# Layer seams of an eight-core encoder trunk: activations turned by DMA transposes instead of TensorE

## What was changed

The transposes of the three seams leave TensorE. SyncE issues, behind each tile's store of x and the next load (for tile 15 ahead of its store), a DMA transpose of `h` into `A3`, and VectorE applies scale and shift in place to `A3`, sixteen operations per tile. ScalarE has no part in it any more. The tiles 13, 14 and 15 are taken at ticks 4, 6 and 8 instead of 1, 3 and 4, and an odd layer's projection leaves the last token group (tg 3) of its first two feature chunks behind the other six pairs. The transposes ahead of layer 0 stay on TensorE.

```diff
-CARRIED = {1: 13, 3: 14, 4: 15}
+CARRIED = {4: 13, 6: 14, 8: 15}
...
-def fc_units(fc):
-    return [(k, tg) for tg in range(4) for k in ("u", "g")]
+ODD_PAIRS = [(fc, tg) for tgs in ((0, 1, 2), (3,)) for fc in (0, 1) for tg in tgs] + [(fc, tg) for fc in range(2, 16) for tg in range(4)]
+ODD_UNITS = [(fc, kind, tg) for fc, tg in ODD_PAIRS for kind in ("u", "g")]
...
 # TensorE, out_stage
-                    if l + 1 < DEPTH and u in TURNED:
-                        transposes(l, TURNED[u])
...
 # ScalarE, out_stage
-                    if l + 1 < DEPTH:
-                        if u in TURNED:
-                            transposed(l, TURNED[u])
...
 # VectorE
+            def modulated(n, t):
+                dve.wait_ge(ld_turn[t % 3], (n, t))
+                dve.wait_ge(dve_done, ("cols", n + 1))
+                for kc in range(16):
+                    h = A3[:, kc, t * 128:(t + 1) * 128]
+                    e.tensor_scalar(h, h, mc(1)[:, kc:kc + 1], mc(0)[:, kc:kc + 1], ALU.mult, ALU.add
+                                    ).then_inc(dve_done.h, dve_done.up(("hT", n, t)))
...
                     if l + 1 < DEPTH and u in TURNED:
-                        transposed(l, TURNED[u])
+                        modulated(l, TURNED[u])
...
 # SyncE, out_stage
                 for t in order:
+                    if t == 15 and l + 1 < DEPTH:
+                        turn(l, 15)
                     sp.wait_ge(dve_done, ("s1", l, t))
                     e.dma_start(out=X[l][t * 128:(t + 1) * 128, :], in_=Fs(3 + t % 3)).then_inc(st_x[t % 3].h, st_x[t % 3].up((l, t), 16))
...
                         load_x(l, t2 + 3)
+                    if t < 15 and l + 1 < DEPTH:
+                        turn(l, t)
+
+            def turn(n, t):
+
+                sp.wait_ge(dve_done, ("h", n, t))
+                e.dma_start_transpose(out=A3[:, :, t * 128:(t + 1) * 128], in_=hrow(n, t)).then_inc(ld_turn[t % 3].h, ld_turn[t % 3].up((n, t), 16))
```

More of the change, by code:

```diff
@@ L475, in program @@
         ld_ug = [sema("ld_ug%d" % i) for i in range(2)]
+        ld_turn = [sema("ld_turn%d" % i) for i in range(3)]
         banks = Banks(tables, semas)
@@ L501, in hrow, with wait_turned @@
             return (HB[0], HB[1], H(14), H(15))[t % 4] if n < 0 else (HB[0], HB[1], H(15))[t % 3]
+        def wait_turned(eng, n, t):
+            if n < 0:
+                eng.wait_ge(mm, ("tr", n, t, 1))
+            else:
+                eng.wait_ge(ld_turn[t % 3], (n, t))
         def on_dve(key, part):
@@ L537, in transposes @@
                     ins.then_inc(mm.h, mm.up(("tr", n, t, q)))
-            def carried(n, tick):
-                if n >= 0 and tick in CARRIED:
-                    transposes(n, CARRIED[tick])
             def out_stage(l):
@@ L612, in lowrank_units @@
                 for t, name in units:
-                    pe.wait_ge(act_done, ("hT", l - 1, t))
+                    if l == 0:
+                        pe.wait_ge(act_done, ("hT", l - 1, t))
                     pe.wait_ge(dve_done, ("hT", l - 1, t))
@@ L628, in lowrank_units @@
                         mm.also(("done", w))
-                    carried(l - 1, LOWRANK_UNITS.index((t, name)) + 1)
             def lowrank_turn(l, t):
@@ L769, in odd_projection @@
             def odd_projection(l):
-                tick = 0
                 k = 0
-                for fc in range(16):
+                for fc, kind, tg in ODD_UNITS:
                     cg, cb = fc // 4, fc % 4
[L774 to L798, removed]
@@ new lines, in odd_projection @@
+                    w = (kind, l, cg)
+                    wv = wview(w, 16, 512)
+                    b = b6()
+                    key = (kind, l, fc, tg)
+                    pe.wait_ge(w_sema(w), w)
+                    pe.wait_ge(dve_done, ("hT", l - 1, 4 * tg + 3))
+                    pe.wait_ge(*banks.put(b, key))
+                    for kc in range(16):
+                        ins = e.matmul(bank(b), wv[:, kc, cb * 128:(cb + 1) * 128], A3[:, kc, tg * 512:(tg + 1) * 512],
+                                       start=kc == 0, stop=kc == 15)
@@ L800, in spatial_turn @@
+                    ins.then_inc(mm.h, mm.up(key))
+                    if cb == 3 and tg == 3:
+                        mm.also(("done", w))
+                    if kind == "g":
+                        if k == 10:
+                            spatial_turn(l)
+                        if k == 12:
+                            spatial_sums(l)
+                        if odd_final(l, k) is not None:
+                            mod_sum(l, odd_final(l, k))
+                        k += 1
             def spatial_turn(l):
@@ L882, in square_and_root @@
                 if t >= hring(n):
-                    act.wait_ge(mm, ("tr", n, t - hring(n), 1))
+                    wait_turned(act, n, t - hring(n))
                 elif n % 2 == 1 and n > 0:
@@ L906, in carried @@
             def carried(n, tick):
-                if n >= 0 and tick in CARRIED:
-                    transposed(n, CARRIED[tick])
                 if n >= 0 and tick == 1:
@@ L924, in out_stage @@
                                      ).then_inc(act_done.h, act_done.up(("root1", l, t)))
-                    if l + 1 < DEPTH:
-                        if u in TURNED:
-                            transposed(l, TURNED[u])
-                        if u >= 1 and OUT_UNITS[u - 1][1] == 3:
-                            square_and_root(l, OUT_UNITS[u - 1][0])
+                    if l + 1 < DEPTH and u >= 1 and OUT_UNITS[u - 1][1] == 3:
+                        square_and_root(l, OUT_UNITS[u - 1][0])
             def take_fm(key, whole=False):
@@ L1030, in odd_projection @@
             def odd_projection(l):
-                tick = 0
                 k = 0
[L1033 to L1047, removed]
+                for tick, (fc, kind, tg) in enumerate(ODD_UNITS, 1):
+                    if kind == "g":
+                        key = ("g", l, fc, tg)
+                        act.wait_ge(mm, key)
+                        if k >= 8:
+                            act.wait_ge(dve_done, ("sgslot", l, k - 8))
+                        elif k == 4:
+                            wait_turned(act, l - 1, 14)
+                        e.activation(out=sgb(k % 8), in_=bank(banks.at(key)), func=AF.Silu
+                                     ).then_inc(act_done.h, act_done.up(("sg", l, fc, tg)))
+                        banks.taken(key, act_done)
+                        k += 1
+                    carried(l - 1, tick)
             def odd_values(l):
@@ L1103, in carried @@
                 if n >= 0 and tick in CARRIED:
-                    transposed(n, CARRIED[tick])
+                    modulated(n, CARRIED[tick])
                 if n >= 0 and tick == 1:
@@ L1308, in even_projection @@
                 ones = AR[:, 65536:65536 + 3612].rearrange("p (h c) -> p h c", c=129)[:, :, 128:129]
-                dve.wait_ge(mm, ("tr", l - 1, 14, 1))
-                dve.wait_ge(mm, ("tr", l - 1, 15, 1))
+                wait_turned(dve, l - 1, 14)
+                wait_turned(dve, l - 1, 15)
                 e.memset(ones, 1.0).then_inc(dve_done.h, dve_done.up(("vones", l)))
@@ L1400, in product @@
                     elif fc >= 1:
-                        dve.wait_ge(mm, ("tr", l - 1, 13 + fc, 1))
+                        wait_turned(dve, l - 1, 16 - fc if fc == 1 else 13)
                     e.tensor_tensor(UB[fc % 3][:, tg * 512:(tg + 1) * 512], bank(banks.at(key)), sgb(k % 8), ALU.mult
@@ L1440, in between @@
                         mod_step(l, odd_step(l, k))
[L1442 to L1450, removed]
+                for tick, (fc, kind, tg) in enumerate(ODD_UNITS, 1):
+                    if kind == "g":
+                        product(fc, tg, k)
+                    carried(l - 1, tick)
+                    if kind == "g":
+                        between(k)
+                        k += 1
             def spatial(l, n, q):
@@ L1898, in odd_projection @@
                 for k in range(64):
-                    fc = k // 4
-                    if k % 4 == 3:
+                    fc, tg = ODD_PAIRS[k]
+                    if tg == 3:
                         sp.wait_ge(dve_done, ("ug", l, fc, 3))
```

## The computation

```python
for l in range(4):
    shift, scale, gate = split(silu(c) @ w_mod[l] + b_mod[l], 3)
    h = rmsnorm(x, g_pre[l]) * (1 + scale) + shift      # x: 2048 tokens x 2048 features
    if l % 2 == 0:   # latent attention + band attention, gated
        y = mla_band_mixer(h, ...)                      # input 2048x5952, output 2048x2048
    else:            # spatial gating: u, v, gate of 2048 features each
        y = spatial_gating_mixer(h, ...)                # input 2048x6144, output 2048x2048
    x = x + gate * rmsnorm(y, g_post[l])
```

## Baseline

| | us |
|---|---|
| three runs | 4712.34, 4725.22, 4906.04 |
| median | 4725.22 |
| span of the profiled execution (slowest core, 4) | 5078.3 |
| spans of cores 0 to 3 in it | 4682.8 to 4720.7, clock 0.991 |
| spans of cores 4 to 7 in it | 5051.0 to 5078.3, clock 0.909 |
| PE busy | 4822.2 (95%) |
| DVE busy | 1852.8 (36%) |
| ACT busy | 1388.6 (27%) |
| PE share of the chain of waits | 88% |

### Its profile

How to read it: one execution, slowest core, us unless ns; L and a number is a source line. 1 busy time by engine, 2 the same in 40 slices (tenths; PEclk the granted TensorE clock), 3 DMA queues, 4 the chain that set the end, 5 groups by cost and what they waited for, 6 DMA issues and landing times.

```text
span 5078.3 us, 66996 instructions; the slowest of 8 cores (4682.8 to 5078.3 us)
## 1 busy us (share of the span) xinstructions
PE 4822.2 (95%) x24638; PEld 2305.5 (45%) x24638; DVE 1852.8 (36%) x3321; ACT 1388.6 (27%) x2701; POOL 512.2 (10%) x765
## 2 busy tenths in 40 slices
PE   0999999999899999999999999999997999999999
PEld 0544443356644444444444534444565444444444
DVE  6542233002545433323455433331126554103543
ACT  0630001136634300001135420011575540001221
POOL 2000000002310000002210000000123000001310
PEclk9878888888778888888899999999999999999999
DMA  9679576133463955553165398763337477423164
GB/s 312 141 149 208 125 173 176 42 101 99 130 143 116 188 142 153 136 113 64 32 156 151 70 201 206 194 184 109 113 107 164 142 180 179 79 54 67 38 170 141
DMA packets 399256, 691.84 MB, mean 136 GB/s; under 512 B 92196, under 2 KB 330052, under 8 KB 355142
## 3 DMA queue, kind: packets, MB, share of 16 engines
q0 software_dynamic: 162000, 272.77, 28.2%
q1 hardware_dynamic: 236936, 414.78, 26.2%
HBM read 666.34 MB, written 159.60 MB: 163 GB/s over the span
## 4 chain that ended last, share of the span: by engine, by line
PE 88%; DMA 5%; DVE 3%; issue 2%; ACT 2%; POOL 0%; DVEq 0%; SPq 0%; ACTq 0%; POOLq 0%
PE PS L784 19%; PE PS L557 15%; PE PS L710 14%; PE PS L580 12%; PE PS L851 9%; PE PS L625 4%; PE PS L752 4%; PE PS L727 3%; PE PS L732 2%; DMA AR<-sg_w_out 1%; PE PS L536 1%; DMA AR<-ab_w_in 1%; DMA A<-w_mod 1%; PE PS L608 1%; ACT AR L1025 1%
## 5 line engine op out<-in xcount | busy, mean ns | idle before, releaser
L784 PE MATMUL PS<-A,AR 128*128 128x512 bf16 x4096 | 982.5, 408 | 0.0
L557 PE MATMUL PS<-AR,A 128*128 128x512 bf16 x4096 | 947.2, 395 | 4.0 <-DMA AR<-sg_w_out 4.0
L710 PE MATMUL PS<-AR,A 128*128 128x512 bf16 x3072 | 735.8, 408 | 6.1 <-DVE AR L1211 6.1
L784 PEld LDWEIGHTS PS<-A,AR 128*128 128x128 bf16 x4096 | 422.2, 103 | 558.5 <-issue 318.2
L557 PEld LDWEIGHTS PS<-AR,A 128*128 128x128 bf16 x4096 | 410.9, 101 | 515.3 <-issue 165.1
L710 PEld LDWEIGHTS PS<-AR,A 128*128 128x128 bf16 x3072 | 317.0, 103 | 426.5 <-issue 245.7
L851 PE MATMUL PS<-AR,A 128*128 128x512 bf16 x2048 | 503.4, 404 | 0.0
L1025 ACT ACTIVATE AR<-PS 128x1024 bf16<-128x1024 f32 (+3 forms) x544 | 435.4, 817 | 227.7 <-PE PS L732 127.8
L580 PE MATMUL PS<-A,AR 128*128 128x512 bf16 x2048 | 492.2, 409 | 2.7 <-DVE AR L1211 2.7
L1185 DVE SCALAR_TENSOR_TENSOR AR<-AR,csF 128x2048 f32<-128x2048 f32 x150 | 351.8, 2345 | 178.2 <-DMA AR<-w_mod 175.8
L1402 DVE TENSOR_TENSOR AR<-PS,AR 128x512 bf16<-128x512 f32 x128 | 88.6, 692 | 703.9 <-ACT AR L1042 703.9
(11 more groups left out here) (120 smaller groups left out, 3487.9 us busy)
## 6 DMA issues: line engine op xcount, KB each, us to landing
AR<-w_mod POOLq DMA_DIRECT2D x96, 1024.0 KB, 9.4
AR<-w_mod SPq DMA_DIRECT2D x64, 1024.0 KB, 6.0
AR<-sg_w_in POOLq DMA_DIRECT2D x24, 2048.0 KB, 26.8
AR<-ab_w_in POOLq DMA_DIRECT2D x22, 2048.0 KB, 22.8
A<-w_mod POOLq DMA_DIRECT2D x32, 1024.0 KB, 20.7
AR<-x SPq DMA_DIRECT2D x32, 1024.0 KB, 8.6
XB<-AR SPq DMA_DIRECT2D x32, 1024.0 KB, 5.9
AR<-XB SPq DMA_DIRECT2D x32, 1024.0 KB, 7.5
```

The source lines that it names most:

```text
L557: ins = e.matmul(bank(b), A3[:, kc, t * 128:(t + 1) * 128], wv[:, kc, :], start=kc == 0, stop=kc == 15)
L710: ins = e.matmul(bank(b), A3[:, kc, t * 128:(t + 1) * 128], wv[:, kc, :], start=kc == 0, stop=kc == 15)
L784: ins = e.matmul(bank(b), wv[:, kc, cb * 128:(cb + 1) * 128], A3[:, kc, tg * 512:(tg + 1) * 512], start=kc == 0, stop=kc == 15)
```

## A guess before measuring

TensorE, busy 95% of the span and 88% of the chain, was taken as the bound. 51 us of transposes and some 13 us of bank waits made 64 us less, with additions beside the path: 4664 us, range 4630 to 4765.

## Measured

The edit cost 0.61% of the run time.

The changed kernel takes 4751.9 us (median of five runs, 4746.84 to 5378.59), the kernel before 4721.96 us in the same session. The ratio is 1.0061, with a 95% interval of 1.0044 to 1.0078: some 29 us more where 64 us less were expected. The ratio leaves out the executions, on either side, in which some cores had a lower granted clock throughout.

The account below looks back on a forecast made before the run.

Parts of the forecast that it names:

- What TensorE does less: Three seams: 48 tiles' transposes leave TensorE, each 1.06 us and all on the path, 51 us less.
- The waits for the two transpose banks: Seams: TensorE's waits for evictions of these banks go, 4.5 us in the first seam, some 13 us in three.
- What is added lies beside the path: Per tile: VectorE, about 60% busy in 13.8 us, gets sixteen operations for eight, 2.7 us more, off the path.
- A transfer of half that load's size should land about in time: SyncE's queue: VectorE wants the tile some 11 us after its normalised row; the next load takes 7.5 us.
- strongest way to the other side: Middle tiles: VectorE stands at slow transposes; 30 us landings make the period 19 us, about 4818 us; slower by over 2%: 0.20.
- a little is given back: Seams' ends: weight loads fill the DMA engines, costing a little of the gain; no size given.
- Its later arrival costs nothing: Odd layers' last group: thirteen units go first, so its later arrival costs 0.

## Review

### Why the prediction was wrong

4664 us, 1.2% less than the kernel before, were forecast, and 4752 us, 0.6% more, were measured. The main cause of the loss is that the last DMA transposes of each seam (the passage from one layer to the next) meet the loads of the next layer's weights: with these loads cut away the kernel took 63 us less.

**What TensorE does less** was sized rightly for the transposes, 48 tiles times 1.06 us, 51 us. The waits for the two transpose banks, put at some 13 us from the first seam alone, were 16.6 us on core 0 (11.2 for ScalarE, 5.4 for VectorE). Both are gone from the trace of the kernel after.

**"What is added lies beside the path" is the step that failed first.** The prediction took VectorE's busy share, 60% of a tile's 13.8 us, as room for 2.7 us more. (13.8 us is the four units alone; with its transposes a tile took 14.71 us.) But VectorE's other time was mostly not free. In each tile it waits 3.1 us and 0.9 us for ScalarE's squares and roots in the middle of its own ordered program. Its slack was only what it waited for TensorE: 1.4 us per tile. The sixteen in-place operations take 3.65 us where eight had taken 2.10 us, 1.55 us more, while TensorE left 1.06 us sooner. So the period of a tile in the middle of the projection was 14.71 us before and 14.71 us after, and these tiles gained nothing; the first tiles did, so that the rest of the projection from a fixed point on took 209.0 us instead of 218.5. With eight of the sixteen operations given to ScalarE the period fell to 14.23 us and this stretch to 200.8 us: VectorE's chain had eaten at least 8.2 us per seam, beside the 9.5 us that were gained.

**"A transfer of half that load's size should land about in time" held for most tiles and failed for the last ones, and this is the main cause of the outcome being slower.** The median transpose landed in 4.6 us, better than the 11 us allowed. But tile 12's and those behind it are issued while the next layer's weights come in, and took up to 24.4 us. VectorE stood 23.2 us at one of them, took nothing out of PSUM, and TensorE waited 15.3, 18.2 and 14.8 us in the three seams. Behind each wait its granted clock was lowered too: at the first seam it was 0.50 in the 10 us in which the wait ended, which is 1.2 instead of 2.4 GHz, and 0.68 on average over 20 us, against 1.00 before the change. With these weight loads cut to one sixteenth (and the layers behind computing with old weights) the kernel took 0.9927 of the time before instead of 1.0061: 63 us. At the first seam TensorE then ran the next layer's first 345 matmuls without a wait and 5.6 us faster, which is an estimate of the clock's share. The prediction had named just this stop as its strongest way to the other side, but for the steady tiles and with landings of 30 us everywhere; it had written "a little is given back" of the seams' ends, where they are.

**With the last four tiles of each seam back on TensorE,** and the DMA transposes kept for the first twelve, nearly all of them ahead of the weight loads, the kernel took 1.0013 of the time before: the large loss was gone, but TensorE had 38 us less to do and nothing of that came out. VectorE's chain is one part of it. The other is the weights: at the first seam the projection was 5.7 us shorter than before the change, and TensorE then waited 8.5 us for the next layer's weights, whose second load landed in 38.1 us instead of 22.9. The prediction had no term for that. Before the change these weights had landed 2.9 us ahead of TensorE's need (issued at 1488.96 us, landed 22.9 us later, used at 1514.72), so a shorter projection need not make the kernel shorter.

**"Its later arrival costs nothing"**, said of the odd layers' last token group, missed by little: TensorE waited 3.3 and 3.1 us for it in the two seams into odd layers. Twelve units go first there, not thirteen.

**The place in SyncE's queue**, the rival cause, is a small part: with tile 12's transpose issued ahead of the second load of x the kernel took 1.0057 of the time before. Nor does it help to let VectorE scale tile 12 only in the next layer: 1.0062, as TensorE then waited 24.6 us for the weights themselves. At the first seam the second load of weights landed in 35.1 us there. That it took 38.1 us with the last tiles back on TensorE, and no DMA transpose issued during it, speaks against the transposes as what delays the weights.

The Trainium skill, in DMA: Bandwidth & Descriptors, section Queues, rings and completion order, says that each DMA engine takes turns between the queues that have work, one whole packet at a time. From that one can argue that a stream of small packets beside one of larger ones gets the smaller share. The traces fit this and don't test it: the profile's packet counts rise by 99,835 for 48 transposes, some 2,080 each of 251 bytes on average, beside weights in packets of 1 KB, and under the weight loads a transpose of 0.5 MB went from 4.6 to up to 24.4 us (median 9.9), while the median 1 MB store of x went from 4.9 to 9.1 us. In the kernel before, without DMA transposes, that store went from 5.0 to 9.6 us too.

**The two together** account for nearly all: with the weight loads cut and the scaling split the kernel took 0.9875 of the time before, 4653.8 us, and 88 of the missing 93 us (64 expected as gain, 29 lost) were back. What stays open: the cut wasn't tried on the kernel before, whose own loads of weights may cost it a little at the seams too (TensorE waited 0.0 us for the odd layers' input weights there), and the cut also removes the waits for late weights that the faster variants show, so 63 us is the upper end for what the loads do to the transposes. The sum is good to some 20 us, the interval of its last ratio. What makes the weight loads late, and what the lowered clock costs by itself, wasn't isolated by a run of its own. The reordering of the odd layers' last token group wasn't tried alone either.

### What to carry to other kernels

An engine's slack is what it waits for the engine that you mean to relieve, not one minus its busy share: waits for a third engine in the middle of its ordered program are part of its period. Before work leaves the bounding engine, read how long the next chain takes per tile; where the work added to it is more than its slack, the gain ends there. Here 1.55 us were added to 1.4 us of slack, in a period of 14.7. A DMA on which an in-order engine waits is to be costed in the stretch with the most traffic, not by its median, because one late landing stops everything that this engine serves. And an engine that is relieved also arrives earlier at what it needs next: here 5.7 us earlier, at weights that came 8.5 us too late.

### What the runs showed of the hardware

- A DMA transpose of a 128 x 2048 bf16 tile within SBUF lands in 4.6 us (median), 0.52 MB at 114 GB/s; a plain 1 MB store landed in 4.9 us beside it, 214 GB/s. Its issue holds SyncE's queue for 2.9 us (median), where a plain DMA takes 0.3 us, and for up to 13.4 us while weights are loaded. The Trainium skill, in Advanced Engine Details and Errata, section X-Bar Transpose (TRN2), has transposing DMAs as fast as regular ones. Here a plain store of the same 0.52 MB landed in 2.6 us at the least, and a transpose in 4.2 us at the least: it was slower, and the measurement decides.
- The second 2 MB weight load of the first seam landed in 22.9 us in the kernel before, and in 35.1 and 38.1 us in two variants where it overlapped the last loads of x. Whether those loads are the cause is not shown.
- Sixteen in-place operations on 128 x 128 bf16 in SBUF took 3.65 us, 228 ns each, and eight that read PSUM 2.10 us, 263 ns each: leaving PSUM saved little, and twice the count cost 1.55 us.
